# Hybrid decoder block on 8 cores: the store of y one place earlier in the DMA queue, and the next tile's normalised rows made ahead of the last conv window's rstd

## The diff under test

Two calls of code are moved and nothing is added or removed. SyncE issues the store of tile n - 1's y behind the load of piece q and no longer behind that of piece r1, so two weight loads (r0, r1) now stand behind it. GpSimd's program runs `pool_window(n, 3)` after the making of `XN` and no longer before it; in the full tile n = 11, where casts are still being issued, one cast that stood before `XN` now stands behind it.

```diff
@@ pool_program
                 pool_window(pool, n, 2)
                 pool_casts(pool, left, 1)
                 pool_heads(pool, n, 2)
-                pool_casts(pool, left, 1)
-                pool_window(pool, n, 3)
                 pool_casts(pool, left, 2)
                 if n + 1 < NT:
                     pool.wait_ge(*sq_x.at((n + 1, 2)))
...
                                                *xn_l.inc((n + 1, b)))
                 TT = tokens(n)
+                pool_window(pool, n, 3)
                 pool_casts(pool, left, len(left))
@@ sync_program
                 load_piece(sp, i)
                 if n == NP and name == ('v', 1) and i == 2:
                     load_x(sp, NP + 1)
-                if n > NP and name == ('r', 1):
+                if n > NP and name == ('q',):
                     store_y(sp, n - 1)
                 if n > NP and n + 1 < NT and name == ('gg', 0):
                     load_x(sp, n + 1)
```

## What the kernel has to compute

```python
u = rms_norm(h, norm_mix_g)
q, k, v, r, a_lr, c_in, g_gla, g_conf = split(u @ w_in)
o = gla_chunked(q, k, v, log_sigmoid(a_lr @ w_alpha_up + b_alpha) / 16)  # decaying state
br_gla = (rms_norm_per_head(o) * silu(r)) @ w_gla_o
c1, c2 = split(c_in)
c = layer_norm(causal_dwconv(c1 * sigmoid(c2), 31 taps))
br_conf = silu(c) @ w_conf_o
h = h + (sigmoid(g_gla) * br_gla + sigmoid(g_conf) * br_conf) @ w_out
a, b = split(rms_norm(h, norm_ffn_g) @ w_up)
h = h + (silu(causal_dwconv(a, 3 taps)) * b) @ w_down
y = rms_norm(h, final_norm_g)        # without the meta tokens
```

## Baseline

| | |
|---|---|
| median of 3 runs | 2868.64 us (2864.85 to 3220.84) |
| profiled execution, device time | 2869.32 us |
| its span, slowest core (core 7) | 2867.8 us (cores 2850.5 to 2867.8) |
| granted TensorE clock, core 7 | 0.955 |
| busy: TensorE, VectorE, ScalarE, GpSimd | 88%, 47%, 39%, 11% |
| chain that ended last | PE 64%, DMA 18%, ACT 6%, DVE 5%, POOL 3% |
| one full tile, n = 12 to 21 | about 225 us |

### One profiled run, no edit

How to read it: one execution, slowest core, us unless ns; L and a number is a source line. 1 busy time by engine, 2 the same in 40 slices (tenths; PEclk the granted TensorE clock), 3 DMA queues, 4 the chain that set the end, 5 groups by cost and what they waited for, 6 DMA issues and landing times.

```text
span 2867.8 us, 41801 instructions; the slowest of 8 cores (2850.5 to 2867.8 us)
## 1 busy us (share of the span) xinstructions
PE 2531.9 (88%) x14822; PEld 1392.8 (49%) x14822; DVE 1340.8 (47%) x2371; ACT 1112.8 (39%) x2291; POOL 316.7 (11%) x459
## 2 busy tenths in 40 slices
PE   1777874799998998998999999999999999899888
PEld 1433443555545545554554554554554554555554
DVE  1655440444535535446445455454453553543544
ACT  2655432415514524424523532531541541452322
POOL 2221111102001101100100200200200200110010
PEclk9988987899999999999999999999999999999999
DMA  9999979883564555555456456356356456555443
GB/s 176 149 152 170 152 182 143 207 287 137 191 215 167 184 198 191 177 199 204 162 199 213 156 197 235 139 195 232 133 192 228 148 191 211 177 178 203 164 161 146
DMA packets 117120, 526.12 MB, mean 183 GB/s; under 512 B 8895, under 2 KB 46702, under 8 KB 67513
## 3 DMA queue, kind: packets, MB, share of 16 engines
q1 hardware_dynamic: 72562, 474.43, 48.1%
q0 software_dynamic: 38576, 38.59, 12.5%
q10 hardware_dynamic: 5783, 10.42, 1.1%
HBM read 534.18 MB, written 55.05 MB: 205 GB/s over the span
## 4 chain that ended last, share of the span: by engine, by line
PE 64%; DMA 18%; ACT 6%; DVE 5%; POOL 3%; issue 3%; ACTq 1%; another core or an unknown queue 0%; DVEq 0%; SPq 0%; POOLq 0%
PE ps L164 62%; DMA wsc<-weights 12%; DMA win<-ct 5%; ACT junk L170 3%; PE ps L167 2%; ACT SC L170 2%; POOL XN L179 1%; ACT a_e L170 1%; DVE H L188 1%; DMA fgb<-final_norm_g 1%; DVE Z L182 1%; DVE HN L179 1%; DVE HN L188 1%; POOL sr_o L182 1%; ACTq L200 1%
## 5 line engine op out<-in xcount | busy, mean ns | idle before, releaser
L164 PE MATMUL ps<-YU,slot 128*128 128x384 bf16 (+3 forms) x3872 | 619.5, 321 | 0.0
L164 PEld LDWEIGHTS ps<-YU,slot 128*128 128x128 bf16 x3872 | 376.6, 97 | 242.2 <-issue 0.5
L164 PE MATMUL ps<-slot,U 128*128 128x512 bf16 (+1 forms) x2112 | 474.1, 384 | 0.8 <-ACT win L170 0.8
L164 PE MATMUL ps<-U,slot 128*128 128x384 bf16 (+1 forms) x2272 | 394.0, 334 | 42.5 <-DVE HN L188 37.6
L188 DVE SCALAR_TENSOR_TENSOR a_e<-ps,vec,a_e 128x384 f32<-128x384 f32 (+1 forms) x484 | 293.3, 606 | 268.8 <-ACT a_e L170 260.3
L164 PE MATMUL ps<-slot,shared 128*128 128x512 bf16 (+1 forms) x1552 | 342.2, 380 | 2.1 <-POOL shared L182 2.1
L164 PEld LDWEIGHTS ps<-slot,U 128*128 128x128 bf16 (+1 forms) x2112 | 207.7, 99 | 258.7 <-issue 22.9
L164 PEld LDWEIGHTS ps<-U,slot 128*128 128x128 bf16 x2272 | 227.2, 101 | 201.4 <-issue 69.5
L170 ACT ACTIVATE a_e<-ps,vec 128x384 f32<-128x384 f32 (+1 forms) x242 | 160.3, 662 | 342.0 <-PE ps L164 340.9
L170 ACT ACTIVATE junk<-H 128x1024 bf16<-128x1024 f32 x130 | 137.3, 1056 | 394.7 <-DVE H L182 272.5
L164 PEld LDWEIGHTS ps<-slot,shared 128*128 128x128 bf16 (+1 forms) x1552 | 151.0, 98 | 186.6 <-issue 8.7
(11 more groups left out here) (141 smaller groups left out, 2670.3 us busy)
## 6 DMA issues: line engine op xcount, KB each, us to landing
slot<-wsc SPq DMA_DIRECT2D x386, 1024.0 KB, 4.9
wsc<-weights POOLq DMA_DIRECT2D x35, 1024.0 KB, 37.1
slot<-wsc SPq DMA_DIRECT2D x22, 768.0 KB, 4.2
H<-xp SPq DMA_DIRECT2D x10, 1536.0 KB, 18.5
H<-xf SPq DMA_DIRECT2D x10, 1536.0 KB, 10.3
y<-H SPq DMA_DIRECT2D x10, 1536.0 KB, 12.0
win<-ct ACTq DMA_DIRECT2D x10, 240.0 KB, 17.3
win<-ct ACTq DMA_DIRECT2D x10, 196.0 KB
```

The source lines that it names most:

```text
L164: return Step(self, self.engine and self.engine.matmul(*a, **k))
```

## Measured

Run time went down by 1.7%.

The changed kernel takes 2819.15 us (median of 5 runs) beside 2870.89 us of the kernel before and the ratio is 0.983, with a 95% interval of 0.9814 to 0.9847. The forecast was 2818.

A forecast was written before the change was run, and what follows sets the result against it. TensorE was taken as the bound, working 88% of the span. 19.1 us for XN and 31 us for the earlier store, 50 us off 2869.3, gave 2819, as median 2818 us; range 2798 to 2848.

The forecast's parts named there:

- XN early: TensorE's wait for XN in the nine full tiles with a successor goes entirely: 2.1 us a tile, 19.1 us.
- The last window's rstd: GpSimd's rstd of a full tile's last window ends about 0.9 us later; the norm has nearly 4 us to spare.
- Tile n = 11: TensorE's wait for XN shrinks by 12 us and its wait ahead of the merges grows as much; gain counted as nothing.
- The store in SyncE's queue: SyncE issues y's store right after VectorE's final scaling, no load late; r0's weights come some 5 us later; cost nothing.
- The window copies: In ten tiles window 1's copy lands 2.4 us earlier, plus 0.7 us of clock: 31 us, between 9 and 43.
- The total: 19.1 us and 31 us make 50 us off the profiled 2869.3 us: 2819, as median 2818 us, a gain of 1.8%.
- The first rival: Window copies get no faster, as gg0 and x take the store's place on their engines; 2840 to 2850 us; chance 0.22.
- The second rival: TensorE's waits for XN and window copies both go, and the clock loss with them: 65 us, 2804 us; chance 0.33.

The follow-up runs named there:

- the kernel whose SyncE queue is quiet: Changed kernel, but SyncE issues gg0's load and those behind it only after TensorE's forward transform of window 1; 2787.46 us, ratio 0.9754 to the kernel before.
- the later x: Changed kernel with the load of the next x behind gc0's weights instead of gg0's; ratio 0.9784 to the kernel before.

## Looking back

### Why the prediction was right, and where it wasn't

The time, 2818 forecast and 2819 measured, and the range hold. Step by step:

- **XN early.** The wait goes entirely and nothing takes its place: shown. The term was too small: 2.1 us a tile were counted, 2.8 came. The prediction counted the waits and left the stops' own cost out, 0.5 us in every tile and 1.6 us more in 15 of 72, where the clock fell. It had a part of this in its upper bound of 22 us; it was 25.
- **The last window's rstd** had 3.2 us to spare where 4 were forecast: `XN` ended 2.1 us ahead of TensorE and not 2.6, and the first product followed 2.8 us after TensorE came and not 3.1.
- **Tile n = 11.** The wait for `XN` fell by 11 us (32 to 21, mean of the cores) and the one ahead of the merges grew by 12 (16 to 28). Right, and shown again by putting the cast back.
- **The store in SyncE's queue.** Issued right behind the scaling, nothing late behind it: right. It lands in 7.7 us on core 5 and not 6 (6.2 to 7.3 on the others, medians), and this matters: the next step counted r1's weights to be through when the copies start.
- **The window copies.** 3.1 us a tile were counted as a middle between 0.9 and 4.3 for all tiles. The mean comes close (6.1 less 2.8 is 3.3), but it is a mean of two kinds of tile: in one the wait is nearly gone and the clock stays up, in the other all of it is still there. Full clock in r0 was forecast for half of the tiles; 54 of 80 had it. That the forecast's 3.1 meets the mean of such a mixture is luck.
- **The total.** The slowest core in the profile gained 3.7 us a tile from both parts together (core 7 before 225.7, core 5 after 222.0), the mean core 6.1; forecast were 5.2. So the forecast's total met the slowest core by an error on each side: too little for XN and the mean, no allowance for the spread between cores. And of the 50 us between these two profiles only 33 lie in the nine intervals between the stores. Another 11 lie ahead of the full tiles' work, for TensorE got past the merges of n = 11 at 517.26 on core 7 before and at 506.00 on core 5 after; over the mean of the cores that is 509.7 and 507.7, so most of the 11 is scatter between cores and not the change.
- **The first rival** (the copies don't get faster) is what happens in the bad tiles. Its reason, that gg0 and x take the store's place, is only half of it: without x the long waits stay, without gg0 and x, or without the store, they go.
- **The second rival's** price, 4.2 us a tile and 2804 us, is short of a clean tile: 217.9 us beside 225.8 is 7.9. My terms made 6.3 of it (2.1 and 4.2). Measured are 2.9 for `XN` with its stops, 4.2 up to the start of r0, and 0.7 for r0 itself, 6.1 us on the mean of 80 tiles before and 5.34 at the full clock; that is 7.8. The prediction had taken r0's 5.45 us from n = 14, among the shortest of the 80, which run up to 7.1. Nine times 7.9 are 71 us, 2798 from 2869, and the kernel whose SyncE queue is quiet leaves 2.46%, which is 71 us of 2869 too.

No run varied what makes a tile good or bad, but the kept traces say much of it. Take the six kernels with the early store and uncut rows (the changed one twice, the store alone twice, the later x, the cast put back), tiles n = 13 to 21, and compare each core with its neighbour (0 and 1, 2 and 3, 4 and 5, 6 and 7) by the time at which they issue the 68 rows, each from its own start. Where the two are within 3 us of each other, 78 of 86 waits are longer than 2.7 us and the store takes 7.9 us (median); where they are further apart, 58 of 346 are, and the store takes 6.2 to 6.5 us. Other pairings show little of it (cores 1 and 2, 3 and 4, 5 and 6, 7 and 0 within 3 us: 29 of 68). In the changed kernel cores 4 and 5 run within 3 us of each other up to n = 18 and have the long waits, and lose them when they drift 7 us apart. So two neighbours in step slow each other's store and weights; this is read from traces and not shown by a run, and that the cores' starts coincide is taken for granted.

### What to carry over

When a wait on a small copy ends long after its bytes should have moved, count rows per copy before moving other traffic about: cut 68 rows into 64 and 4 and look again. A transfer moved out of the way helped here only where the queue behind it had emptied by the time that mattered, so look for what it pushes there. Price a stop of TensorE with the instructions around it: stops of 2.1 us cost 2.6 us at the full clock and 4.2 us where the clock fell. And read a gain on the mean of the cores and of the tiles as well as on the slowest core, whose number changes hands between runs.

### What the runs showed of the hardware

- In the changed kernel r0 ran at the full clock (5.34 us) after a wait for the copies of up to 1.6 us; between 1.7 and 2.7 us it did in some tiles and in others not; after 2.9 us and more it never did, and took up to 7.1 us. These lengths are no rule: in the kernel before, one r0 ran at the full clock after 3.4 us of wait. The granted clock of the six transforms after a wait of 4.1 us and of 5.6 us was 0.50, which is 1.2 GHz.
- One DMA of 68 rows of 2 KB among weights took 12.4 to 14.6 us from issue to landing before the change. Cut into 64 and 4 rows, with the store early, the last piece had landed 4.1 to 11.5 us after its issue, and TensorE waited at most 7.3 us in all ten tiles together.
- 1.5 MB of stores, alone 5.3 us, took 6.2 to 6.5 us with two weight loads right behind and the neighbour core over 3 us out of step, and 7.9 us with it in step (medians over the six kernels above).
